# Sparse attention: probabilities scaled by row before they are turned, values stationary in column halves, the three branches summed in PSUM

### Which function is being tuned?

```python
def nsa_mixer(h, w_q, q_norm, w_out, shared, cos, sin):
    ...
    gates = jax.nn.sigmoid(proj[..., NSA_Q_WIDTH:].astype(jnp.float32)).reshape(B, S, N_BRANCH, NSA_HEADS)
    ...
    def attend(args):
        ...
        s_c = jnp.einsum('bqhgd,bchd->bhgqc', qp, kc) * scale
        p_c = masked_softmax(s_c, cmp_end[None, :] <= t[:, None])
        o_c = jnp.einsum('bhgqc,bchd->bqhgd', p_c.astype(vc.dtype), vc)
        ...
        p_s = masked_softmax(s_s, m_s[:, :, None])
        o_s = jnp.einsum('bhgqk,bhqkd->bqhgd', p_s.astype(vs_g.dtype), vs_g)
        ...
        p_w = masked_softmax(s_w, m_w)
        o_w = jnp.einsum('bhgqk,bkhd->bqhgd', p_w.astype(vw.dtype), vw)
        o = g[:, :, 0] * o_c + g[:, :, 1] * o_s + g[:, :, 2] * o_w
        return o.reshape(B, Q_BLOCK, NSA_Q_WIDTH).astype(h.dtype)
    ...
    return out.swapaxes(0, 1).reshape(B, S, NSA_Q_WIDTH) @ w_out
```

### What does the change do?

The pair loop puts the 8 pairs of heads outside and the token tiles and the two branches inside. VectorE scales the rows of the probabilities by gate over row sum before they are turned. The turned rows are copied for both heads in one ScalarE instruction. The value product has 64 columns of values stationary and streams the 128 turned rows, one head into each half of the PSUM partitions, so that its output is already turned; both branches and all key tiles add into the same bank, which the compressed branch's product of 512 columns has started. After each pair ScalarE and VectorE split the bank into `hh` and `hl`. The compressed branch ahead only turns its probabilities and keeps them in `ptc`; its scores and shifts alternate between two pairs of banks. There are three slots of probabilities, two of turned rows, and the values run three steps behind the scores. The output buffer `no`, its accumulation and the 32 transposes are gone. The renamed semaphores are left out below.

```diff
@@ buffers
-        no = take(TT * D, at).rearrange("p (t n) -> p t n", t=TT)
+        ptc = take(KVH * T, at).rearrange("p (g n) -> p g n", g=KVH)
+        ptbuf = take(4 * T, at + KVH * T).rearrange("p (s i t) -> p s i t", s=2, i=2)
-        pbuf = take(4 * T, at).rearrange("p (k t) -> p k t", k=4)
-        ptbuf = take(2 * T, at + 4 * T).rearrange("p (k t) -> p k t", k=2)
+        pbuf = take(6 * T, at).rearrange("p (k t) -> p k t", k=6)
+        rope_t = pbuf[:, 4:6, :]
-        rope_t = ptbuf
@@ TensorE: compressed branch, end of the stage
             pe.wait_ge(rp_rdy, r)
-            for t in range(TT):
-                if t:
-                    pe.wait_ge(cs_sub, t)
+            def compressed_scores(t):
+                if t >= 2:
+                    pe.wait_ge(cs_sub, t - 1)
                 for h in range(16):
                     rows = slice(64 * (h % 2), 64 * (h % 2) + 64)
-                    m = nc.tensor.matmul(ps[:, h % 2, h // 2 * 32:h // 2 * 32 + 32], nq[rows, h // 2, t * P:(t + 1) * P],
-                                         kcT[rows, h // 4, :], start=True, stop=True)
+                    m = nc.tensor.matmul(ps[:, CS_BANK[t % 2] + h % 2, h // 2 * 32:h // 2 * 32 + 32],
+                                         nq[rows, h // 2, t * P:(t + 1) * P], kcT[rows, h // 4, :], start=True, stop=True)
                 m.then_inc(cs_ps, 1)
-                if t == 0:
-                    pe.wait_ge(gate_rdy, 2)
+            def compressed_turn(t):
+                pe.wait_ge(cs_p, t + 1)
                 if t:
-                    compressed_pv(pe, t - 1)
-            compressed_pv(pe, TT - 1)
-            pe.wait_ge(cs_oe, TT)
+                    pe.wait_ge(cs_te, t)
+                for g in range(KVH):
+                    m = nc.tensor.transpose(ps[:, 6, g * P:(g + 1) * P], pbuf[:, t % 2, g * P:(g + 1) * P], ident[:, :])
+                m.then_inc(cs_t, 1)
+            for t in range(TT):
+                compressed_scores(t)
+                if t:
+                    compressed_turn(t - 1)
+            compressed_turn(TT - 1)
+            pe.wait_ge(cs_te, TT)
             attention_pe(pe)
-            pe.wait_ge(at_og, 32)
...
-        PAIRS4 = [(t, g, br, j) for t in range(TT - 1, -1, -1) for g in range(KVH) for br in range(2) for j in range(2)]
+        CS_BANK = (0, 4)
+        STEPS = [(p, t, br) for p in range(KT) for t in range(TT - 1, -1, -1) for br in range(2)]
+        PER_PAIR = 2 * TT
+        NS = len(STEPS)
         S_BANK = (0, 6)
+        P_SLOTS = 3
         def attention_pe(pe):
-            NP = len(PAIRS4)
             def mask(w):
-                n = (PAIRS4[w][0] + 1) * P
+                n = (STEPS[w][1] + 1) * P
                 if w >= 2:
                     pe.wait_ge(at_e, 2 * w - 2)
                 for i in range(2):
@@ TensorE: pair loop
                                      start=True, stop=False, skip_group_check=True)
             def scores(w):
-                t, g, br, j = PAIRS4[w]
+                p, t, br = STEPS[w]
                 n = (t + 1) * P
                 for i in range(2):
                     rows = slice(64 * i, 64 * i + 64)
-                    m = nc.tensor.matmul(ps[:, S_BANK[w % 2] + i, 0:n], nqr[rows, 2 * g + j, t * P:(t + 1) * P],
-                                         (k_sel, k_win)[br][rows, g, 0:n], start=False, stop=True,
+                    m = nc.tensor.matmul(ps[:, S_BANK[w % 2] + i, 0:n], nqr[rows, p, t * P:(t + 1) * P],
+                                         (k_sel, k_win)[br][rows, p // 2, 0:n], start=False, stop=True,
                                          skip_group_check=True)
                 m.then_inc(at_s, 1)
             def turn(w):
-                t = PAIRS4[w][0]
-                pe.wait_ge(at_e, 2 * w + 2)
+                t = STEPS[w][1]
+                pe.wait_ge(at_p, w + 1)
                 if w:
-                    pe.wait_ge(at_ta, w)
-                    pe.wait_ge(at_tv, w)
+                    pe.wait_ge(at_tc, w)
                 for i in range(2):
                     for kt in range(t + 1):
                         m = nc.tensor.transpose(ps[:, 2 + i, kt * P:(kt + 1) * P],
-                                                pbuf[:, 2 * (w % 2) + i, kt * P:(kt + 1) * P], ident[:, :])
+                                                pbuf[:, 2 * (w % P_SLOTS) + i, kt * P:(kt + 1) * P], ident[:, :])
                 m.then_inc(at_t, 1)
+            def compressed_values(p):
+                if p >= 2:
+                    pe.wait_ge(ot_l, p - 1)
+                nc.tensor.matmul(ps[:, 4 + p % 2, :], vblk[:, p // 2, p % 2 * P:p % 2 * P + P], ptc[:, p // 2, :],
+                                 start=True, stop=False, skip_group_check=True)
             def values(w):
-                t, g, br, j = PAIRS4[w]
...
-                                             start=(kt == 0), stop=(kt == t))
+                p, t, br = STEPS[w]
+                if w % PER_PAIR == 0:
+                    compressed_values(p)
+                pe.wait_ge(at_tc, w + 1)
+                c = p // 2 * 64
+                for kt in range(t + 1):
+                    for i in range(2):
+                        m = nc.tensor.matmul(ps[64 * i:64 * i + 64, 4 + p % 2, t * P:(t + 1) * P],
+                                             (v_sel, v_win)[br][:, kt, c:c + 64],
+                                             ptbuf[:, w % 2, i, kt * P:(kt + 1) * P],
+                                             start=False, stop=(kt == t), skip_group_check=True)
                 m.then_inc(at_o, 1)
             pe.wait_ge(nsa_r, 3)
             mask(0)
-            for w in range(NP + 2):
-                if w < NP:
+            for w in range(NS + 3):
+                if w < NS:
                     scores(w)
-                if w >= 2:
-                    values(w - 2)
-                if 0 <= w - 1 < NP:
-                    turn(w - 1)
-                if w + 1 < NP:
+                if w >= 3:
+                    values(w - 3)
+                if 0 <= w - 2 < NS:
+                    turn(w - 2)
+                if w + 1 < NS:
                     mask(w + 1)
         def nsa_round(act):
@@ ScalarE
+            def compressed_turned(t):
+                act.wait_ge(cs_t, t + 1)
+                nc.scalar.activation(ptc[:, :, t * P:(t + 1) * P], ps[:, 6, :].rearrange("p (g n) -> p g n", g=KVH),
+                                     ACT.Copy).then_inc(cs_te, 1)
             for t in range(TT):
                 act.wait_ge(cs_sub, t + 1)
                 nc.scalar.activation(pbuf[:, t % 2, :], pbuf[:, t % 2, :], ACT.Exp).then_inc(cs_exp, 1)
                 if t:
-                    compressed_out(act, t - 1)
-            compressed_out(act, TT - 1)
-            NP = len(PAIRS4)
-            for w in range(NP + 1):
-                if w < NP:
-                    n, grp = (PAIRS4[w][0] + 1) * P, w // 2
+                    compressed_turned(t - 1)
+            compressed_turned(TT - 1)
+            for w in range(NS + 3):
+                if w < NS:
+                    n = (STEPS[w][1] + 1) * P
                     act.wait_ge(at_mx, w + 1)
-                    if w >= 2:
-                        act.wait_ge(at_t, w - 1)
-                    if w % 2 == 0 and grp >= 2:
-                        act.wait_ge(at_og, grp - 1)
+                    if w >= P_SLOTS:
+                        act.wait_ge(at_t, w - P_SLOTS + 1)
                     for i in range(2):
                         u = 2 * w + i
-                        nc.scalar.activation(pbuf[:, 2 * (w % 2) + i, 0:n], ps[:, S_BANK[w % 2] + i, 0:n], ACT.Exp,
+                        nc.scalar.activation(pbuf[:, 2 * (w % P_SLOTS) + i, 0:n], ps[:, S_BANK[w % 2] + i, 0:n], ACT.Exp,
                                              bias=small[:, 16 + u % 8:17 + u % 8],
                                              accum_out=small[:, 24 + u % 8:25 + u % 8]).then_inc(at_e, 1)
-                if w:
...
-            nc.scalar.activation(no[:, t, :], ps[:, 2:4, :].rearrange("p b n -> p (b n)"), ACT.Copy).then_inc(cs_oe, 1)
+                if 0 <= w - 2 < NS:
+                    n = (STEPS[w - 2][1] + 1) * P
+                    act.wait_ge(at_t, w - 1)
+                    if w >= 4:
+                        act.wait_ge(at_o, w - 3)
+                    nc.scalar.activation(ptbuf[:, w % 2, :, 0:n], ps[:, 2:4, 0:n], ACT.Copy).then_inc(at_tc, 1)
+                if w >= PER_PAIR + 2 and (w - 2) % PER_PAIR == 0:
+                    p = (w - 2) // PER_PAIR - 1
+                    act.wait_ge(at_o, PER_PAIR * (p + 1))
+                    nc.scalar.activation(hh[:, p, :], ps[:, 4 + p % 2, :], ACT.Copy).then_inc(ot_h, 1)
         def nsa_dve_round(dve):
             dve.wait_ge(nsa_r, 1)
@@ VectorE
-            for t in range(TT):
+            wide = lambda x: x.unsqueeze(2).broadcast_to((P, 16, 32))
+            by_head = lambda t: pbuf[:, t % 2, :].rearrange("p (h n) -> p h n", h=16)
```

(109 more changed lines are left out.)

### What did one profiled run look like?

How to read it: one execution, slowest core, us unless ns; L and a number is a source line. 1 busy time by engine, 2 the same in 40 slices (tenths; PEclk the granted TensorE clock), 3 DMA queues, 4 the chain that set the end, 5 groups by cost and what they waited for, 6 DMA issues and landing times.

```text
span 3116.4 us, 38696 instructions
## 1 busy us (share of the span) xinstructions
PE 2879.7 (92%) x14842; PEld 2325.6 (75%) x14842; DVE 1687.2 (54%) x2387; ACT 1105.0 (35%) x1614; POOL 65.2 (2%) x70
## 2 busy tenths in 40 slices
PE   3999999999988799999999998899999986989999
PEld 2898778888775577778787786578887765878787
DVE  5666566765454556543333556548677476343342
ACT  1321233223323545433222456733232434342231
POOL 1004000000000000000000010000000000000000
PEclk7999999999999699799999999999999998999999
DMA  5550346564433000023332331033444662223232
GB/s 192 172 166 1 98 135 194 158 191 141 152 94 111 1 1 1 1 81 86 101 90 85 123 112 49 1 83 108 142 146 149 233 142 68 78 76 102 83 105 68
DMA packets 407670, 321.14 MB, mean 103 GB/s; under 512 B 14082, under 2 KB 395116, under 8 KB 407532
## 3 DMA queue, kind: packets, MB, share of 16 engines
q1 hardware_dynamic: 331264, 237.19, 26.0%
q10 hardware_dynamic: 74732, 77.84, 7.8%
q0 software_dynamic: 1536, 4.20, 0.5%
HBM read 293.05 MB, written 19.86 MB: 100 GB/s over the span
## 4 chain that ended last, share of the span: by engine, by line
PE 79%; DVE 10%; ACT 5%; issue 3%; DMA 2%; POOL 1%; ACTq 0%; SPq 0%; DVEq 0%; POOLq 0%
PE ps L448 53%; PE ps L426 4%; PE ps L442 4%; PE ps L885 2%; PE ps L430 2%; PE ps L2603 1%; DVE ada_acc L1741 1%; PE ps L871 1%; PE ps L858 1%; PE ps L1609 1%; DVE ada_first L524 1%; DVE h_area L1745 1%; DVE h_area L1743 1%; ACT whi L385 1%; PE ps L1650 1%
## 5 line engine op out<-in xcount | busy, mean ns | idle before, releaser
L448 PE MATMUL ps<-hh,whi 128*128 128x512 f32 x1744 | 690.9, 396 | 4.4 <-DVE xT L2433 1.6
L448 PE MATMUL ps<-hh,wlo 128*128 128x512 f32 x1744 | 680.6, 390 | 0.0
L448 PE MATMUL ps<-hl,whi 128*128 128x512 f32 x1744 | 680.0, 390 | 0.0
L389 DVE TENSOR_TENSOR wlo<-raw,whi 128x2048 fp32r<-128x2048 f32 x198 | 453.8, 2292 | 361.0 <-ACT whi L385 360.9
L385 ACT ACTIVATE whi<-raw 128x2048 fp32r<-128x2048 f32 x198 | 377.4, 1906 | 407.6 <-PE ps L448 256.9
L448 PEld LDWEIGHTS ps<-hh,whi 128*128 128x128 f32 x1744 | 328.4, 188 | 78.4 <-issue 11.8
L448 PEld LDWEIGHTS ps<-hl,whi 128*128 128x128 f32 x1744 | 328.5, 188 | 70.5 <-issue 3.8
L448 PEld LDWEIGHTS ps<-hh,wlo 128*128 128x128 f32 x1744 | 328.2, 188 | 69.2
L448 PE MATMUL ps<-hid_h,whi 128*128 128x512 f32 x756 | 306.7, 406 | 0.0
L448 PE MATMUL ps<-hid_l,whi 128*128 128x512 f32 x756 | 298.4, 395 | 0.0
L448 PE MATMUL ps<-hid_h,wlo 128*128 128x512 f32 x756 | 298.4, 395 | 0.0
(11 more groups left out here) (403 smaller groups left out, 4220.6 us busy)
## 6 DMA issues: line engine op xcount, KB each, us to landing
raw<-in_ffn_w_in SPq DMA_DIRECT2D x44, 1024.0 KB, 6.0
ada_ring<-in_ada_w ACTq DMA_DIRECT2D x82, 512.0 KB, 4.0
raw<-in_ffn_w_up SPq DMA_DIRECT2D x32, 1024.0 KB, 5.3
raw<-in_ffn_w_down SPq DMA_DIRECT2D x32, 1024.0 KB, 5.7
raw<-in_ffn_w_out SPq DMA_DIRECT2D x32, 704.0 KB, 4.6
raw<-in_hgrn_w_in SPq DMA_DIRECT2D x16, 1024.0 KB, 5.8
raw<-in_attn_w_qkv SPq DMA_DIRECT2D x12, 1024.0 KB, 5.1
s_area<-cp_dram SPq DMA_DIRECT2D x6, 2048.0 KB, 9.8
```

The costliest lines, as they stand in the source:

```text
L389: nc.vector.tensor_tensor(wlo[:, par, :], raw[:, par, :], whi[:, par, :].bitcast(F32), ALU.subtract).then_inc(w_lo, 1)
L448: m = nc.tensor.matmul(ps[:, bank, :], tile(w, kt, j), x[:, kt, :], start=(kt == 0 and n == 0), stop=(kt == k - 1 and n == 2))
```

### What were the times without the change?

| what | us |
|---|---|
| median of 3 runs (lowest, highest) | 3121.17 (3116.88, 3121.68) |
| the profiled execution, span | 3116.4 |
| TensorE busy, whole span | 2879.7 (92%) |
| VectorE, ScalarE busy, whole span | 1687.2, 1105.0 |
| pair loop, 1103 to 1304 us: TensorE, VectorE, ScalarE busy | 189.25, 117.42, 96.34 |
| in it, ScalarE: exponentials (128), copies of turned rows (64) | 66.3, 27.9 |
| in it, VectorE: maxima (64), copies of turned rows (64) | 52.7, 31.4 |

### What happened to the run time?

The edit saved 1.1% of the run time.

The changed kernel takes 3083.13 us (median of 4 runs, 3078.09 to 3093.55); the kernel before, run beside it, 3119.03 us. The ratio is 0.9892, with a 95% interval of 0.987 to 0.9913: some 34 us faster. The profiled execution spans 3076.3 us, where that of before spanned 3116.4 us.

What follows compares the result with a forecast made beforehand. The prediction took TensorE to bound the stage, with everything after waiting for it. Compressed branch 16, pair loop 20 and tail 6 us sum to 42 us saved, so 3079 us, range 3056 to 3106.

Steps and rivals of the forecast that it cites:

- the term of the compressed branch: Compressed branch ahead of the pair loop: value products leave, scores and shifts of neighbouring tiles overlap, 42 us to 26 us.
- the largest term: Pair loop: 201 us to 181 us, a gain of 20 us, mainly from faster short and middle steps.
- Value products keep their count: Pair loop, long steps: masks, scores, turns and the value products' count stay, so 4.05 us becomes about 3.9 us.
- Short steps no longer in a row, the clock holds, a longer lag: Pair loop: three probability slots and one more step of lag cut short steps from 2.52 to about 1.8 us; clock holds.
- the 2.52 us of a short step: Pair loop before: short steps 2.52 us apart, each said to wait for maximum, exponential, turn and copy in a row.
- the forecast's rival: Pair loop: new chain leaves TensorE waiting every step, clock falls to half, loop grows some 70 us, 3150 us; slower 0.10.
- their eight wider successors: Pair loop: eight added products of 512 columns, put at 7.5 us in all, not all of it hidden.
- the 15.1 us of value products: Compressed branch: its value products, 15.1 us of TensorE nearly all on the path, are taken off it.
- Tail: 6 us forecast: After the pair loop: 5.74 us of output turns and their waits disappear, output product starts on finished pairs; 6 us.

### Why the prediction came true, and where its reasons did not

The forecast was 3079 us (3056 to 3106), by 16 us from the compressed branch, 20 us from the pair loop and 6 us from the tail. The time came to 3083 us. The trace gives 9, 21 and 7 us. The sum came out close, the term of the compressed branch was too large, and the reason for the largest term was wrong. That the pair loop took 180 us where 181 us were forecast was luck: the forecast left the value products at their old price, and with each of them issued twice, which brings about that price back, the same loop took 214 us.

The main cause of the measured gain is that the value products became cheaper. Each has 64 columns of values stationary, and neighbours, one of each head, lie in different column halves and run side by side: in a long step (four key tiles) their records, two to a product, start in pairs, 7 ns within a pair and 109 ns from pair to pair, where before, with 128 stationary columns, they started one by one, 111 ns apart. TensorE's time for them fell from 90.8 to 49.1 us. With each product issued twice, so that they took their old time again, the changed kernel needed 3119 us, what it needed before the change. And half of the products left out of the kernel before, with its order and lag as they were, made the loop as short as the change did, 180 us against 201 us.

**"Value products keep their count", so a long step stays near 3.9 us: this step failed.** The count stayed, the price did not. The forecast took a swap of operands at the same count for no change, and missed that two records could now run in the time of one. It is not the narrower operand that made them cheap: with all key tiles of one head issued before those of the other, the records of one column half by itself started 109 ns apart, as with 128 stationary columns, only the middle of the block ran side by side, and the kernel was some 15 us slower. A sign stood in the kernel before: the records of its scores, whose two heads lie in two halves of the rows, already start in pairs, 6 ns apart. The Trainium skill, in "TensorE: Matmul & The Clock Gate", section "LDWEIGHTS (loading the stationary operand)", says that a load's time goes with its columns, columns over 1.2 in ns; an estimate by it is 107 ns for 128 and 53 ns for 64. The first is near the 111 ns measured with 128 columns; the second is not borne out, since one half by itself kept a pace of 109 ns. The load records themselves went from 192 to 137 ns (medians), but those of the turns, with 128 columns, took 141 ns. That the two column halves run side by side agrees with the Trainium skill, "TensorEngine Tiling (Array Packing)", section "Key Properties": different tiles can load and multiply in parallel.

**Short steps no longer in a row, the clock holds, a longer lag: right as facts, wrong as the source.** The granted clock in the loop went from 0.92 to 0.99. But the forecast's reason for the 2.52 us of a short step, a wait for maximum, exponential, turn and copy in a row, was misread. The chain of waits in the kernel before holds TensorE's own work there and no wait (value products, turns, mask, scores: 2.52 us), at a granted clock of 0.50:

```profile
1294.27 1.04 PE ps L885 x4
1295.31 0.43 PE ps L871 x2
1295.74 0.32 PE ps L850 x2
1296.06 0.73 PE ps L858 x4
```

```profile
1290.00:1304.00 14.00, 13.04 (x62) 10.93 (x61) 6.72 (x22) 5.21 (x26) 0.00 (x0) 0.50 0.00 1
```

When only the order of the kernel before was changed, so that short steps stood between long ones, the clock of its loop rose to 1.00, the loop went from 201.2 to 194.4 us and the kernel gained 5 us. The longer lag was not needed for the gain as such: with the old lag and the row scaling left out, the changed kernel took 3076 us. With the old lag and the scaling it took 3153 us, with TensorE waiting for the scaling in nearly every step; so the lag is what the scaling needs. That is the forecast's rival, a chain that leaves TensorE waiting, close to the 3150 us named, though the clock of the loop was 0.91 and did not fall to half. What the lag gains without the scaling was not run.

**Compressed branch, 42 to 26 us forecast, 33.1 us measured.** The branch's own value products left as forecast, and their eight wider successors cost 9.0 us in the loop, against 7.5 us. What was too large is the 15.1 us of value products, taken to lie nearly all on the path: they alone make 42 into 27 us. In the kernel before, VectorE weighted a tile's probabilities while TensorE was in these products, so that this work cost nothing on the path:

```profile
1082.32 3.78 PE L834 MATMUL ps<-nsa_area 128*128 128x256 f32 x8 [2.26 <-DVE nsa_area L1083]
...
1083.64 0.69 DVE L1036 TENSOR_TENSOR nsa_area<-nsa_area 128x512 f32<-128x512 f32 x1
```

With the products gone, it stands in the open, by an estimate some 8 us in four tiles of 2.0 us. The chain of waits over one tile of the changed kernel (L802 are the scores, L811 the turn):

```profile
1067.72 3.58 PE ps L802 x32
1071.33 0.70 DVE nsa_area L1014
1072.05 0.70 DVE nsa_area L1015
...
1074.65 0.70 DVE nsa_area L1025
1075.40 1.11 PE ps L811 x4
1076.51 3.58 PE ps L802 x32
```

It repeats every 8.8 us (10.2 us before): VectorE shifts the next tile (L1014 to L1016) before it weights this one (L1021 to L1025, 2.0 us), the turn waits for that, and the next scores stand behind the turn in TensorE's queue. TensorE waited 13.2 us so in the four tiles, and its clock in the stretch was 0.50, lower than the 0.56 of before. Whether another order of these would be faster was not tried.

**Tail: 6 us forecast.** The last value product now ends right at the first output product, where 6.8 us lay between them.

**What stays open.** The single effects do not add up. The old loop of 201.2 us, less 34.2 us (the changed loop with each value product issued twice against once) and 6.8 us (order), plus 9.0 us of moved products, would be 169.2 us; the loop takes 180.0 us. The 10.8 us are hardly new waits for ScalarE, which now copies both heads' rows: the value products waited 15.3 us for it, and 15.5 us in the kernel before with only the order changed. But the turns start late. Their weight loads stood idle for 10.8 us that no wait explains ("issue"), which the kernel before does not have:

```profile
L855 PEld LDWEIGHTS ps<-ident,nsa_area 128*128 128x128 f32 x320 | 33.8, 141 | 12.4 <-issue 10.8 <-DVE nsa_area L1044 1.6
```

In each step the first turn starts 203 ns after the last value product's record, and the second turn 165 ns after the first; with only the order changed in the kernel before these were 111 and 117 ns. Over 63 steps that is 8.8 us, most of the difference. No run shows why; the value products ahead of the turns now have 64 columns stationary in place of 128.

### What carries over to other kernels?

Price a small matmul by the distance from one record's start to the next, read record by record: the mean over a block hides that two run side by side. A swap of operands that leaves the count as it is can halve the time, if it lets neighbours in program order lie in different halves of the columns. Before a term is taken off the path, ask what ran behind it for free. Work moved into a pipelined chain (here a row scaling) needs its step of lag with it, or it costs more than it saves. When a forecast sums to the right time, test each term still: here the term of the right size had the wrong cause.

### What did the runs show of the hardware?

In long steps, at a granted clock of 1.00, records of products of 4-byte data with 128 rows (two records to a product) start 111 ns apart with 128 columns stationary and 64 streamed, 110 ns with 128 and 128, and 109 ns with 64 stationary and 128 streamed in one column half by itself. When neighbours alternate between the two halves, they start in pairs, 7 ns within a pair and 109 ns from pair to pair. The alternation alone was worth some 15 us of the kernel. A turn with 128 columns started 203 ns after value products with 64 stationary columns, and 111 ns after those with 128. Row scaling of 128x512 in SBUF, in place, took VectorE 0.48 us, less than the 0.69 us of an equally wide copy out of PSUM in the kernel before.
